# Loops over layers and recurrence heads written out, and one projection piece moved within step 5

## What was changed

The loops over the layers (all five engines) and over the recurrence heads (all but GpSimd) become Python loops, so that every instruction of both layers and of all heads stands in the program by itself and the values of its waits are constants. A wait of `wait_alone` on a constant no longer adds to `passed`. The loop over the expert rounds stays a hardware loop. In the plan of the forgetting heads the piece a3.3 goes from slot 0 of step 5 to slot 3 of step 5.

```diff
@@ PLAN_FX
     4: [[], ["a3.2@2"], [], [], [], []],
-    5: [["a3.3@2"], [], [], [], [], []],
+    5: [[], [], [], ["a3.3@2"], [], []],
     6: [[], [], ["o@6"], [], ["h@6"], []]}
@@ wait_alone
             engine.wait_ge(semaphore, value)
-            engine.sem_inc(passed, 1)
+            if not isinstance(value, int):
+                engine.sem_inc(passed, 1)
@@ sync (scalar, tensor, vector likewise; gpsimd: layers only)
-            with sp.Fori(0, depth) as layer:
+            for layer in range(depth):
...
-                    with sp.Fori(1, HEADS) as head:
+                    for head in range(1, HEADS):
                         t = layer * HEADS + head
@@ scalar
-            with act.Fori(0, depth) as layer:
+            for layer in range(depth):
...
-                    with act.Fori(0, HEADS) as head:
+                    for head in range(HEADS):
```

More of the change, by code:

```diff
@@ L1297, in _ @@
                 norm_turn(0, 0, j)
-            with pe.Fori(0, depth) as layer:
+            for layer in range(depth):
                 meet(pe, layer, 0)
                 if stop > 1:
-                    with pe.Fori(0, HEADS) as head:
+                    for head in range(HEADS):
                         t = layer * HEADS + head
@@ L1609, in _ @@
                                zeros.unsqueeze(1).to_broadcast([P, D // P, P])).then_inc(s_zfill, 16)
-            with pool.Fori(0, depth) as layer:
+            for layer in range(depth):
                 wait_alone(pool, met, all_met(layer, 0))
@@ L1931, in attend_dve @@
                 v.wait_ge(t_out, ONE + layer * ALL + ALL)
-            with v.Fori(0, depth) as layer:
+            for layer in range(depth):
                 meet(v, layer, 0)
@@ L1943, in _ @@
                     wait_alone(v, h_const, layer * 32 + 32)
-                    with v.Fori(0, HEADS) as head:
+                    for head in range(HEADS):
                         t = layer * HEADS + head
```

## What the kernel has to compute

```
for layer in range(DEPTH):                       # DEPTH = 2
    u = _rmsnorm(h, norm_mix[layer])
    proj = u @ w_in[layer]
    hq, hf, hi, hg, dq, dk, dv, fq, fk, fv, ff = jnp.split(proj, split_at, axis=-1)
    o_a = _hgrn2(hq, hf, hi, hg, lb_all[layer], hgrn_norm[layer], valid)       # 4 recurrence heads of 128
    o_b = _diff_attn(dq, dk, dv, diff_lambda[layer], ...)                      # 4 heads, two softmax maps
    o_c = _fox_attn(fq, fk, fv, ff, fox_bias[layer], fox_norm[layer], valid)   # 4 forgetting heads
    h = h + jnp.concatenate([o_a, o_b, o_c], axis=-1) @ w_out[layer]
    u = _rmsnorm(h, norm_ffn[layer])
    h = h + _hier_moe(u, ...)                    # top-1 group, top-2 experts in it, SwiGLU
h = _rmsnorm(h, norm_final)
```

## The kernel as it stood

| | before |
|---|---|
| time, median of 3 runs | 3507.93 us (3498.95 to 3516.86) |
| profiled execution, own time / span | 3510.26 us / 3508.3 us |
| granted clock of TensorE, mean | 0.93 |
| busy: TensorE / VectorE / ScalarE / GpSimd | 88% / 44% / 24% / 5% |
| chain that ended last, by engine | PE 67%, DVE 11%, DMA 11%, issue 6%, ACT 3%, DVEq 1% |
| instructions in the profile | 50945 |

### One profiled run, no edit

How to read it: one execution, slowest core, us unless ns; L and a number is a source line. 1 busy time by engine, 2 the same in 40 slices (tenths; PEclk the granted TensorE clock), 3 DMA queues, 4 the chain that set the end, 5 groups by cost and what they waited for, 6 DMA issues and landing times.

```text
span 3508.3 us, 50945 instructions
## 1 busy us (share of the span) xinstructions
PE 3099.0 (88%) x16912; PEld 2002.1 (57%) x16912; DVE 1528.4 (44%) x2625; ACT 831.2 (24%) x1917; POOL 168.7 (5%) x239
## 2 busy tenths in 40 slices
PE   7999788898894999999689997888888959999995
PEld 5666556676543555555356664566764435555553
DVE  4666435644325232323346664355543353232324
ACT  4333124432110111111133331344321101111113
POOL 1300000000000000000200000000000000000002
PEclk9999999988896999999889999997979969999997
DMA  4920100001003999999801000000010059999996
GB/s 159 255 57 12 44 13 7 8 7 61 11 37 147 410 404 412 402 409 404 310 26 31 29 24 20 13 7 8 19 49 18 38 208 404 410 409 411 406 414 244
DMA packets 136561, 592.59 MB, mean 169 GB/s; under 512 B 13001, under 2 KB 47817, under 8 KB 119017
## 3 DMA queue, kind: packets, MB, share of 16 engines
q1 hardware_dynamic: 105688, 491.42, 35.7%
q0 software_dynamic: 20400, 72.69, 6.2%
q10 hardware_dynamic: 10336, 26.75, 2.0%
HBM read 524.56 MB, written 66.26 MB: 168 GB/s over the span
## 4 chain that ended last, share of the span: by engine, by line
PE 67%; DVE 11%; DMA 11%; issue 6%; ACT 3%; DVEq 1%; POOL 1%; POOLq 0%; ACTq 0%; SPq 0%
DMA arena<-w 8%; PE ps L1122 7%; PE ps L1524 6%; PE ps L1446 6%; PE ps L1530 6%; PE ps L1163 6%; PE ps L1565 4%; PE ps L1555 4%; PE ps L1402 3%; PE ps L1218 3%; PE ps L1257 3%; PE ps L1244 3%; PE ps L1342 2%; DMA arena<-u_rows,arena 2%; PE ps L1582 2%
## 5 line engine op out<-in xcount | busy, mean ns | idle before, releaser
L1163 PE MATMUL ps<-arena 128*128 128x260 f32 x1024 | 285.9, 412 | 4.0 <-DVE arena L1767 3.4
L1122 PE MATMUL ps<-arena 128*128 128x512 f32 (+1 forms) x768 | 262.3, 500 | 7.4 <-ACTq L590 3.6
L1524 PE MATMUL ps<-arena 128*128 128x512 f32 x544 | 248.3, 610 | 8.5 <-DMA arena<-w 6.3
L1834 DVE TENSOR_REDUCE negmax<-ps 16x1 f32<-16x16 f32 (+8 forms) x216 | 151.3, 704 | 233.8 <-PE ps L1223 232.7
L814 ACT ACTIVATE arena<-ps,negmax 16x16 f32<-16x16 f32 (+8 forms) x216 | 151.0, 699 | 415.1 <-DVE negmax L1834 413.6
L1565 PE MATMUL ps<-arena 128*64 128x256 f32 x2176 | 242.3, 381 | 0.0
L1325 PE MATMUL ps<-arena 128*128 128x256 f32 x1024 | 229.6, 382 | 14.3 <-ACT arena L907 14.3
L1530 PE MATMUL ps<-arena 128*128 128x256 f32 x1088 | 240.4, 379 | 0.0
L1555 PE MATMUL ps<-arena 128*128 128x512 f32 x544 | 239.1, 592 | 0.0
L1530 PEld LDWEIGHTS ps<-arena 128*128 128x128 f32 x1088 | 206.7, 190 | 42.6 <-issue 16.3
L1446 PE MATMUL ps<-arena 128*128 128x512 f32 x512 | 222.4, 592 | 0.0
(11 more groups left out here) (346 smaller groups left out, 4162.2 us busy)
## 6 DMA issues: line engine op xcount, KB each, us to landing
arena<-w SPq DMA_DIRECT2D x204, 2048.0 KB, 22.3
xg<-arena POOLq DMA_DIRECT2D x51, 512.0 KB, 12.2
xg<-arena ACTq DMA_DIRECT2D x34, 512.0 KB
arena<-w_in SPq DMA_DIRECT2D x16, 1024.0 KB, 5.8
xg<-arena ACTq DMA_DIRECT2D x68, 128.0 KB, 9.5
arena<-w_in SPq DMA_DIRECT2D x16, 512.0 KB, 4.1
arena<-w_out SPq DMA_DIRECT2D x2, 4096.0 KB, 14.2
u_rows<-arena SPq DMA_DIRECT2D x16, 512.0 KB, 2.6
```

The source lines that it names most:

```text
L1122: mm = pe.matmul(dst[0:hi - lo, a:b], w[:, k, lo:hi], uT[:, k, a:b], start=(k == 0), stop=(k == KD - 1))
L1163: mm = pe.matmul(out, w_qk[b][:, k, :], uT[:, k, lo:hi], start=(k == 0), stop=(k == KD - 1), skip_group_check=True)
L1524: mm = pe.matmul(ps[:, 0, :], XT[:, c, :], W1[0][:, c, :], start=(c == 0), stop=(c == KD - 1))
L1834: v.tensor_reduce(negmax[0:r, at:at + 1], flat[0:r, side:side + wide_], AX.X, ALU.max, negate=True)\
```

## Timing with the edit

The kernel now needs 1.3% less time.

| | before | after |
|---|---|---|
| time, median | 3503.44 us (3498.92 to 3516.86, 4 runs) | 3458.28 us (3455.29 to 3461.49, 4 runs) |
| ratio to before | | 0.9865 (95% interval 0.9834 to 0.9896) |
| profiled execution, own time / span | 3510.26 / 3508.3 us | 3461.49 / 3459.6 us |
| attention stages of both layers, sum | 1070.0 us | 1030.5 us |
| TensorE idle in them | 153.6 us | 131.7 us |

A forecast was written before the change was run, and what follows sets the result against it. TensorE was taken to bound the head stages, weight transfers the expert stage. Gains of 14 (moved piece), 2.5 (layer turn) and 5 us (clock) summed to 21.5 us off 3507.9, so 3486 us, range 3462 to 3510.

The forecast's parts named there:

- The direction: Whole kernel: chance of faster by over 0.5% 0.50, within 0.5% 0.41, slower 0.09.
- the moved piece: Step 5 in the attention stage: moving a3.3 behind both copies shortens TensorE's wait by 1.8 us each, 14 us.
- 5 us of clock: After the wait for the copy: shorter TensorE idle time spares part of a 21 us window at 1.2 GHz, 5 us.
- eight places: Four per layer where TensorE waits 3.52 us for the copy of turned weights; at most 28 us, 14 us taken.
- the loops at 2.5 us: Entry of layer 1: TensorE idled 3.62 us, writing loops out gives back 2.5 us; register arithmetic costs little.
- the rows: Trace of dependent VectorE operations, prologue and routing: both start 0.19 us apart, so register arithmetic ahead of waits costs little.
- The way to the other side: Bank 2 waits grow 3 us at all eight places, or head starts delay as much: 3532 us; chance of slower 0.09.

## Review

### Why the prediction was wrong

**The direction and the moved piece.** The forecast was 21.5 us less, to 3486 us, in a range of 3462 to 3510; the measured time is 3458 us, below the range. The moved piece was put at 14 us of wait plus 5 us of clock. With the move alone the kernel took 3486.4 us against 3504.9, 18.5 us less (ratio 0.9958, 0.9938 to 0.9978, which is 15 us, 8 to 22): the sum fits, but by luck, since its parts don't. The prediction counted eight places with a wait of 3.52 us. There were six; there the stretch between the scores of two steps became 1.1 to 1.6 us shorter, not 1.8. At the other two, at the last differential head of each layer, TensorE waited 2.89 us for a copy on ScalarE, and with the move 1.51 us and then 3.06 us at the next step, so nothing was gained. In the profile of that kernel only 4.8 us in the attention stages came from idle time, not 14, and 15.7 us from TensorE's busy time, not 5, since the granted clock there was 0.91 and not 0.90 and 0.89; part of that is the scatter of the clock between executions. That the scores of the next step would wait for the PSUM bank that the piece now fills late came as said: 1.07 us in the changed kernel, beside 0.56 us left of the 3.52.

**The step that failed: the loops at 2.5 us.** The prediction said that the trace shows little price for register arithmetic ahead of waits, because dependent VectorE operations started 0.19 us apart with constants and with register values alike, and it counted only the turn of the layer loop. With all loops written out and the piece left in place the kernel took 3467.1 us against 3504.9, 38 us less (ratio 0.988, 0.9845 to 0.9915). This is the main part of the measured 45 us. Between the two profiles 39.5 us of the gain fell in the two attention stages, 21.9 us of it as idle time of TensorE and the rest as busy time, in layer 1, where the granted clock was 0.92 and not 0.89.

**Why the rows misled.** The observation was right and is so after the change: still 0.19 us. But those operations have one wait each, and its register value is ready before the wait is met. The price stands where two waits follow one another: the register instruction of the second runs only once the first is met. Hand-overs on ScalarE and VectorE with one wait took 0.03 to 0.04 us from the producer's end to the consumer's start; those with two took 0.12 to 0.16 us, and 0.03 to 0.04 us once the consumer's loops were written out. One line of ScalarE, the exponentials, has both kinds: 126 hand-overs with two waits took 0.12 us and 60 with one 0.03 to 0.04 us. The Trainium skill, page "Advanced Engine Details and Errata", section "Sequencer Loop", has engine instructions pushed into a queue where they wait for their semaphore, while control instructions are executed by the sequencer itself; the traces agree with that, with 0.04 us for a single wait and one sequencer entry of 0.04 us and its gaps in between for a pair.

**The main cause, by its own test.** With every loop and the piece left as they were, and only two waits in a row swapped at four places of ScalarE and VectorE, the kernel took 3483.8 us against 3503.7, 20 us less (ratio 0.9943, 0.9924 to 0.9963); the hand-overs at these places fell to 0.03 to 0.04 us and TensorE's idle time in the attention stages by 12.6 us. Such hand-overs with two waits happened with the consumer idle 294 times in the two attention stages (126 + 88 + 62 + 18), at some 0.09 us each: 26 us if all were on the path, of which about half shows as idle time of TensorE; that the others end while TensorE works ahead is the likely reason and was not measured. That 20 us were gained and not 12.6 leaves about 7; busy time in the stages was 3.7 us less, and the rest lies within the spread of the runs.

**The rest of the 38 us.** With the loops of all engines but TensorE written out the kernel took 3481.8 us (24.5 us less), which is this effect plus part of the layer turn. With TensorE's loops alone written out, and its lone waits no longer counted in `passed`, it took 3498.0 us (7 us less, ratio 0.9973, 0.9949 to 0.9997). On TensorE another cost stands beside the registers: hand-overs from ScalarE to the projection's matmuls took 0.14 us before, still 0.14 us with all loops written out but the counting kept, and 0.05 us without the counting. The 20 us of the swapped waits, the 7 us of TensorE and the 3.8 us of the layer turn make some 30 of the 38 us, as part of the turn is in the 7 already; the rest is within the intervals. The turn of the layer loop, from the first transposes of the combination to the first matmul of layer 1, went from 35.2 to 31.4 us with the loops out, 3.8 us where 2.5 were forecast. The kernel that kept only TensorE's loops still showed 2.30 us of "issue" at TensorE's own turn, and one that kept all but TensorE's showed 2.57 us at ScalarE's, so each engine pays for its own jump, and all at once. The chain of waits of the kernel before at ScalarE's turn, and of the changed kernel at the same point:

```profile
1772.39 0.07 ACTq L883
1772.45 2.55 issue
1775.01 0.03 ACTq L883
1775.04 0.06 issue
1775.10 0.01 ACTq L590
1775.12 0.79 issue
1775.91 1.22 PE ps L1122
```
```profile
1753.53 0.06 issue
1753.59 0.56 ACTq L591
1754.15 0.04 issue
1754.19 1.22 PE ps L1123
```

The Trainium skill, page "Runtime: NRT & Kernel Launch", section "Instruction fetch mechanics", says that a taken branch to code outside of what is held forces a fetch before the engine can go on. The 2.55 us at this jump agree with it; that they are a fetch was not tested. The six back jumps of the loop over recurrence heads show nothing of the kind: the recurrence stages took 709.8 us before and 708.5 us with the loops written out, and 707.2 us in a kernel that kept all loops.

**The way to the other side.** Longer waits for bank 2 and code that comes late at head starts were named as the way to a slower kernel. Neither came: the wait for bank 2 was 1.07 us, and the recurrence stages took 705.8 us in the changed kernel, not more than the 709.8 us before.

**What stays open.** With all loops out but the counting of passed waits kept the kernel took 3476.0 us; with neither, 3467.1 us. The ratios' intervals overlap (0.9902 to 0.9949 and 0.9845 to 0.9915), so what the counting costs in time is open. The traces show that it costs something: without it TensorE's idle time in the attention stages was 134.2 us, with it 138.7 us. How much of each gain passed through the clock can't be split cleanly either: the mean granted clock went from 0.923 to 0.934 between executions of the kernel before itself, with times from 3495 to 3518 us.

### What to carry to other kernels

Where an instruction has two waits whose values come from registers, put the wait that is met first ahead and the one that is met last behind: here this order alone gave 20 of 3504 us, with no longer code. When a trace is asked whether register arithmetic costs anything, compare the hand-over from producer to consumer separately for consumers with one wait and with several; a chain of operations with single waits shows no price. What stands between a wait and the work counts too, such as an increment of a counter of one's own: on TensorE it was the difference between 0.14 and 0.05 us. And look at what an engine's in-order queue does ahead of the result that the bottleneck waits for: 2.8 us for a later step, 1.0 us of it a wait for ScalarE, stood before a copy of 0.7 us.

### What the runs showed of the hardware that was not expected

- A second wait with a register value adds 0.08 to 0.12 us to a hand-over on ScalarE and VectorE (0.12 to 0.16 against 0.03 to 0.04 us).
- A semaphore increment by the sequencer between a lone wait and a matmul of TensorE adds 0.09 us to the hand-over (ScalarE L788 to TensorE L1181: 0.14 us with register values and with constants alike, 0.05 us without the increment).
- At the jump back of the layer loop stood 2.55 us on ScalarE (2.40 to 2.62 us in the other kernels that kept its loop) and 2.30 us on TensorE; the jumps of the loop over recurrence heads showed no cost.
- Less idle time didn't always come with a higher clock, in single profiles: with TensorE's loops alone written out idle time fell by 14.4 us and the granted clock of the attention stages was 0.87 and 0.88 (0.90 and 0.89 before); with the piece moved it fell by 4.8 us and the clock was 0.91 in both. Between executions of the unchanged kernel the mean clock scattered by 0.011, so how much of this is the kernel's stays open.
